# Differential attention on one core: cached-key products of both maps paired, and VectorE's first maximum placed ahead of the mix

**Trace summary.** How to read it: one execution, slowest core, us unless ns; L and a number is a source line. 1 busy time by engine, 2 the same in 40 slices (tenths; PEclk the granted TensorE clock), 3 DMA queues, 4 the chain that set the end, 5 groups by cost and what they waited for, 6 DMA issues and landing times. The chain is left out here.

```text
span 3644.5 us, 53056 instructions
## 1 busy us (share of the span) xinstructions
PE 3431.3 (94%) x21752; PEld 2713.4 (74%) x21752; DVE 1967.9 (54%) x4472; ACT 800.1 (22%) x1867; POOL 603.8 (17%) x714
## 2 busy tenths in 40 slices
PE   6999999888979999999989999999997999999995
PEld 2347554776459999999955446888844999999995
DVE  5653364896355445555323674888724555444442
ACT  2121200221121111111131004666612111111112
POOL 0120000031002222222200000111110122222221
PEclk9999999999979999999999999999998999999998
DMA  9840120423328888889840112000122688888885
GB/s 362 324 163 24 46 98 26 165 83 141 121 79 302 294 291 290 291 294 308 278 140 24 46 46 64 18 19 19 50 108 101 208 306 295 292 297 309 294 283 202
DMA packets 296244, 647.28 MB, mean 178 GB/s; under 512 B 12333, under 2 KB 28097, under 8 KB 294338
## 3 DMA queue, kind: packets, MB, share of 16 engines
q1 hardware_dynamic: 244546, 508.14, 38.3%
q0 software_dynamic: 51456, 135.75, 12.8%
HBM read 580.53 MB, written 57.02 MB: 175 GB/s over the span
## 5 line engine op out<-in xcount | busy, mean ns | idle before, releaser
L1429 PE MATMUL ps<-big,ring 128*128 128x144 f32 x8192 | 1029.3, 287 | 4.9 <-ACT big L1904 4.9
L1429 PEld LDWEIGHTS ps<-big,ring 128*128 128x128 f32 x8192 | 1012.9, 190 | 13.4 <-issue 12.7
L1453 PE MATMUL ps<-big,ring 128*128 128x144 f32 x4096 | 508.3, 286 | 0.0
L1453 PEld LDWEIGHTS ps<-big,ring 128*128 128x128 f32 x4096 | 504.6, 190 | 0.0
L2700 DVE TENSOR_TENSOR big<-big,ps 128x144 f32<-128x144 f32 x256 | 77.9, 304 | 431.6 <-ACT big L1917 428.1
L1917 ACT ACTIVATE big<-ps 128x144 f32<-128x144 f32 x256 | 74.5, 291 | 955.3 <-PE ps L1429 955.3
L1288 PE MATMUL ps<-ring,yT 128*128 128x512 f32 x576 | 252.9, 596 | 7.8 <-DVE yT L2470 3.5
L1042 PE MATMUL ps<-ring 128*128 128x512 f32 x576 | 250.2, 592 | 0.0
L782 POOL DMA_INDIRECT x_res<-big,yT x120 | 189.2, 1577 | 328.1 <-DVE big L2671 300.7
L1288 PEld LDWEIGHTS ps<-ring,yT 128*128 128x128 f32 x576 | 108.4, 191 | 138.9 <-issue 130.1
L743 POOL DMA_INDIRECT big<-x_gathered,yT x120 | 117.9, 983 | 553.7 <-issue 396.4
(11 more groups left out here) (465 smaller groups left out, 4549.7 us busy)
## 6 DMA issues: line engine op xcount, KB each, us to landing
ring<-in_moe_wg SPq DMA_DIRECT2D x64, 2048.0 KB, 10.1
ring<-in_moe_wu SPq DMA_DIRECT2D x64, 2048.0 KB, 13.2
ring<-in_moe_wd SPq DMA_DIRECT2D x64, 2048.0 KB, 11.3
ring<-in_w_mod SPq DMA_DIRECT2D x24, 2048.0 KB, 18.5
big<-aff_t POOLq DMA_DIRECT2D x30, 512.0 KB, 4.1
ring<-in_w_in_even SPq DMA_DIRECT2D x7, 2048.0 KB, 8.2
ring<-in_w_in_odd SPq DMA_DIRECT2D x6, 2048.0 KB, 7.8
big<-x_res POOLq DMA_DIRECT2D x24, 512.0 KB, 8.1
```

The lines of the kernel that those rows point to most:

```text
L1429: last_mm = mm(ps[:, 3 + f % 2, g * CAP:(g + 1) * CAP], w[u - n0][:, k, c * P:(c + 1) * P], xsT[b][:, k, :], start=k == 0, stop=k == DK - 1)
L1453: last_mm = mm(ps[:, 5 + d % 2, 0:CAP], w[4 + d // 4][:, k, (d % 4) * P:(d % 4 + 1) * P], hid[:, k, :], start=k == 0, stop=k == DK - 1)
```

**Timings so far.**

- time, median of 3: 3648.76 us (3648.74 to 3649.1)
- the profiled execution's own time: 3646.32 us
- its span in the profile: 3644.5 us
- TensorE busy (matmul): 3431.3 us, 94%
- VectorE busy: 1967.9 us, 54%
- ScalarE busy: 800.1 us, 22%
- first and last exponential of the attention start at: 2238.4 us and 2629.3 us
- TensorE, VectorE, ScalarE busy from 2500 to 2550 us: 48.32, 42.24, 32.20 us of 50
- granted TensorE clock from 2500 to 2550 us: 1.00

**Task.**

```python
def diff_attention(q, k, v, lam):          # q: (1, 1024, 8 heads, 2 maps, 64)
    ...
    def block(qi):                         # 128 queries at a time
        s = jnp.einsum("bqhmd,bkhmd->bhmqk", qi, k).astype(jnp.float32) * scale
        p = jax.nn.softmax(s, axis=-1)
        a = p[:, :, 0] - lam * p[:, :, 1]
        return jnp.einsum("bhqk,bkhe->bqhe", a.astype(v.dtype), v)
    o = lax.map(block, qb)
...
def odd_latent(h, ck, cv, w_in, lam, lam_init, subln_g, w_out):
    ...
    keys = jnp.concatenate([ck..., k], axis=1)      # 128 cached + 1024 latent
    vals = jnp.concatenate([cv, v], axis=1)
    o = diff_attention(q, keys, vals, lam)
    return diff_output(o, subln_g, lam_init, w_out)
```

**Modification.** On TensorE, the cached-key product of map 0 leaves the scores of map 0 and is issued at the head of the scores of map 1, beside the cached-key product of map 1, in the other half of the rows. With it moves the increment of `a.s` that says that map 0 is complete; the increment for map 1 moves to its last latent product. On VectorE, the maximum of map 0 of step n+2 is placed ahead of the mix of step n+1; the maximum of map 1 stays behind the mix.

```diff
                     own, other = qTa[near, h, q * P:(q + 1) * P], qTs[h % 2][far, q * P:(q + 1) * P]
+                    if m:
+                        mm(ps[:, 2, 0:P], qTa[far, h, q * P:(q + 1) * P], ckT[far, h, :],
+                           start=True, stop=True, tile_position=(0, 0)).then_inc(s("a.s"), 1)
+                        mm(ps[:, 5, 0:P], own, ckT[near, h, :], start=True, stop=True, tile_position=(64, 0))
                     for c in (0, 256):
                         mm(ps[:, 3 * m, c:c + 256], own, kTa[near, h, c:c + 256],
                            start=True, stop=True, tile_position=(64 * m, 0))
-                        mm(ps[:, 3 * m + 1, c:c + 256], other, kTs[h % 2][far, c:c + 256],
-                           start=True, stop=True, tile_position=(64 - 64 * m, 0))
-                    mm(ps[:, 3 * m + 2, 0:P], own, ckT[near, h, :],
-                       start=True, stop=True, tile_position=(64 * m, 0)).then_inc(s("a.s"), 1)
+                        i = mm(ps[:, 3 * m + 1, c:c + 256], other, kTs[h % 2][far, c:c + 256],
+                               start=True, stop=True, tile_position=(64 - 64 * m, 0))
+                    if m:
+                        i.then_inc(s("a.s"), 1)
...
-                def maxima(n):
+                def maxima(n, maps=range(2)):
...
-                    for m in range(2):
+                    for m in maps:
                         dve.wait_ge(*at("a.s", 2 * n + m + 1))
...
                 for n, (h, q) in enumerate(steps):
+                    if n + 2 < len(steps):
+                        maxima(n + 2, (0,))
                     if n + 1 < len(steps):
                         mix(n + 1)
                     if n + 2 < len(steps):
-                        maxima(n + 2)
+                        maxima(n + 2, (1,))
```

**Predicted.** The prediction took a ring of waits through TensorE and VectorE to bound the attention: half a microsecond over 64 steps, 32 us, plus 4 us for extra work, 3648.8 + 36 = 3685 us, between 3661 and 3708.

**Effect.** The kernel now needs 0.81% more time.

The kernel after takes 3678.11 us (median of 4 runs, 3677.96 to 3679.09) against 3648.75 us for the kernel before beside it: 29.4 us slower, ratio 1.0081 with a 95% interval of 1.0064 to 1.0099. The forecast of 3685 us, with a range of 3661 to 3708, held the time.

The account below looks back on a forecast made before the run.

Parts of the forecast that it names:

- The circle: Attention step: transposes, cached pair, maximum 0, mix, maximum 1, output and signals close a ring of 6.4 us against 5.9 undisturbed.
- One way round named: Attention: the transposes ahead of map 0's increment wait until VectorE, last in its step, has emptied bank 7.
- TensorE sets the pace: Attention before the change: TensorE work without a hole, about 5.9 us in an undisturbed step, bounds the step.
- the pairing: Cached-key products on TensorE: pairing saves about 0.2 us a step, 13 us in all, if TensorE stays the limit.
- The other side: Attention: VectorE still empties bank 7 in time, TensorE keeps the pace, 3636 us; chance of faster 0.11.
- The extra work of a head: Attention steps with a head's output turned or a mix slowed beside GpSimd come on top again, perhaps dearer: 4 us added.

**Why the prediction was right, and where it was not.**

The main cause of the 29 us is a circle of waits that only the two halves of the change together close. With TensorE's half, the signal that map 0 is complete comes from the cached-key pair behind the eight transposes. With VectorE's half, VectorE stands still in front of the mix until that signal is there. Behind it come the mix, the second maximum and the output, and TensorE's next cached-key pair waits for them, by two ways. The step went from 5.85 to 6.40 us. TensorE's half alone took 3647.2 us, VectorE's half alone 3640.2, beside a kernel before of 3650.3; both together cost 29.4 us, 3678.1 against 3648.8. Halving the mix in the changed kernel shortened the operation by 0.60 us and the step by 0.60.

- **The circle and its length: right.** The prediction added transposes, cached pair, maximum 0, mix, maximum 1, output and signals to 6.4 us; the trace after has 6.40. That it met the value so closely is luck: single terms were off and cancelled. Each maximum holds the engine for 1.27 us, not 1.35, before the next operation starts, and the pair's way to the maximum is 0.59, not 0.38.
- **One way round named, two there.** The prediction closed the circle through bank 7, which VectorE has to empty ahead of the transposes. The same circle closes through the second map's exponential, for which the pair waits too, and the way that was named is the shorter one, by 0.05 us. With the bank's wait moved behind four transposes alone, the step stayed at 6.40 (3680.8 us); with the pair's first product freed from the exponential alone, it was 6.35 (3680.6 us); with both, 6.02 (3661.0 us). So the forecast was right in what comes back late, and incomplete in what has to be opened to be rid of it.
- **"TensorE sets the pace" before: only half of it.** TensorE's work does fill 5.85 us, but VectorE and ScalarE have a circle of the same 5.85 us: maximum to exponential 1.44, from the first exponential through the second to the mix 2.62, mix 1.79. Pairing alone brought TensorE's work to 5.64 us and left the step at 5.85. The prediction priced the pairing at 13 us if TensorE stays the limit; alone it gave 3, which the interval does not tell from none.
- **The other side, 3636 us if VectorE still empties bank 7 in time: not reached by either half.** It would need the new order to break the old circle and the pair to shorten TensorE's work, without the late signal that ties the one to the other; no run had this, so it is argued and not shown.
- **The extra work of a head: the term was mis-sized.** The prediction put 4 us on top. Before, a typical head's eight steps take 49.46 us, 2.66 more than eight undisturbed ones; after, 7 x 6.40 + 8.64 = 53.44, 2.24 more. Over the seven heads that have such steps, and some of those before are longer than the typical one, the extra falls from 20.9 us to 15.7: about 5 us off the loss and not 4 on it. Part of this is the mix: its mean over 64 steps falls from 1514 ns to 1419, since GpSimd's products no longer meet it. Together with 0.55 us a step, about 34 us where the forecast had 32, and about 1 us more in the first and last steps, this makes the 30 us by which the attention grew.

The Trainium skill, in "TensorE: Matmul & The Clock Gate", section "Part 3: Packing small matmuls — row/col tiling", says that products in different row groups of the array run at the same time, with starts about 4 ns apart. The trace agrees: the two cached-key products start at 2508.94 and 2508.95. The pairing did what it should on its engine; it was the signal tied to it that cost.

**What to carry to other kernels.**

Before moving an operation ahead in one engine's queue, write down what its input waits for, and follow that through the other engines until you come back to the same queue: where the sum round such a circle exceeds every engine's own work, it, and not the busy share, is the step's length. When an operation is bound to a later signal by one edit and placed in front of other work by a second, price the two together; each may be harmless or good alone. And where two circles are nearly equally long, opening one alone moves the time little, so test them alone and together.

**What the runs showed of the hardware that was not expected.**

A mix that meets a GpSimd product can take twice its time; four of the 64 did. The timeline of the kernel before:

```profile
2400.90 1.93 POOL L836 TENSOR_TENSOR misc<-misc,gst 128x1024 f32<-128x1024 f32 x1
...
2401.11 2.94 DVE L2780 SCALAR_TENSOR_TENSOR hT<-hT,gst 128x1152 f32<-128x1152 f32 x1
```

The mix issued 0.21 us behind the product takes 2.94 us in place of 1.42 and ends 1.22 us after the product does. In three other heads it is the tiny operation ahead of the mix that met the product, and took 1.96 us in place of 0.22:

```profile
2349.59 1.96 DVE L2777 SCALAR_TENSOR_TENSOR gst<-gst,lamc 128x1 f32<-128x1 f32 x1
```

In the kernel after, such products fall into VectorE's wait for the cached-key pair, as this one, whose 1.90 us lie for the most part between the output's last operation and the next maximum:

```profile
2414.09 0.08 DVE L2805 DVE_READ_ACCUMULATOR hT<-hT 128x1 f32 x1
2415.51 1.36 DVE L2772 TENSOR_REDUCE gst<-ps 128x1 f32<-128x1152 f32 x1 [1.34 <-PE ps L1534]
```

```profile
2414.09 1.90 POOL L836 TENSOR_TENSOR misc<-misc,gst 128x1024 f32<-128x1024 f32 x1
```

The Trainium skill, in "SBUF — State Buffer", section "Who interferes with whom", says that a VectorE instruction with two inputs in SBUF contends with a GpSimd instruction that reads SBUF, that the ports they share are an exclusive lock, and that the order of issue decides who waits. The mix has two such inputs, and 1.22 of its 1.42 us lie behind the product's end, which agrees but for 0.20 us. What decided over the tiny operation the trace does not show: it is listed 0.05 us ahead of the product both where it was held (2349.59) and where it went through and the mix was held (2400.85). The maximum has its input in PSUM; above it overlaps the product's last 0.48 us and keeps its 1.36 us.
